# Last head pair of a fused first stage: its sigmoids, scans, exponentials and scalings taken up one or two projection blocks elsewhere

### Which function is being tuned?

```python
h = rmsnorm(x, norm1_w)
p = h @ w_in                                  # 20 blocks of 128 columns
p_rw = p + mu[0] * (prev - p) + mu[1] * (nxt - p)   # token shift, 16 of the blocks
r, k, v, wd, ad, gd = split(p_rw);  p_pool = rest of p
kk = normalise(k * k_k);  g = sigmoid(gd) @ g_up
for d in (0, 1):                              # two directions
    decay = exp(-c * sigmoid(w0[d] + tanh(wd) @ w_up[d]))   # cumulated by a scan in chunks of 64
    a = sigmoid(a0[d] + ad @ a_up[d])
    kd = k * (1 + (a - 1) * k_a)
    o += wkv7_scan(r, decay, kd, v, kk, a, reverse=(d == 1))
    bonus += sum(r * kd * r_k) * v
pooled: window sums of p_pool, then a small product
```

### What was edited?

The tables alone change. `middle(16)`, `middle(17)`, the last pair's `sigmoids` and its `exponentials` move by one or two blocks on ScalarE; `shift(17)`, `behind(3)` and `term(2)`, `term(3)` move by one on VectorE. No operation is added or removed.

```diff
-SCALAR_MIDDLE = {..., 16: (15,), 18: (16,), 22: (17, 19)}
+SCALAR_MIDDLE = {..., 16: (15,), 17: (16,), 18: (17,), 22: (19,)}
-SCALAR_SIGMOIDS = {8: (0,), 11: (1,), 13: (2,), 19: (3,)}
-SCALAR_EXPS = {9: (0,), 12: (1,), 14: (2,), 20: (3,)}
+SCALAR_SIGMOIDS = {8: (0,), 11: (1,), 13: (2,), 17: (3,)}
+SCALAR_EXPS = {9: (0,), 12: (1,), 14: (2,), 18: (3,)}
-VECTOR_SHIFT = {..., 17: (16,), 19: (17,), 21: (19,)}
+VECTOR_SHIFT = {..., 17: (16,), 18: (17,), 21: (19,)}
-VECTOR_BEHIND = {10: (0,), 13: (1,), 16: (2,), 20: (3,)}
-VECTOR_TERM = {12: (0,), 15: (1,), 21: (2, 3)}
+VECTOR_BEHIND = {10: (0,), 13: (1,), 16: (2,), 19: (3,)}
+VECTOR_TERM = {12: (0,), 15: (1,), 20: (2, 3)}
```

More of the change, by code:

```diff
@@ L554 @@
 TENSOR_BONUS = {22: (0, 1, 2, 3)}
-SCALAR_MIDDLE = {2: (0, 1), 3: (3,), 4: (4,), 5: (5,), 7: (6, 7), 9: (8,), 10: (9, 10), 14: (13,), 15: (14,), 16: (15,), 18: (16,), 22: (17, 19)}
+SCALAR_MIDDLE = {2: (0, 1), 3: (3,), 4: (4,), 5: (5,), 7: (6, 7), 9: (8,), 10: (9, 10), 14: (13,), 15: (14,), 16: (15,), 17: (16,), 18: (17,), 22: (19,)}
 SCALAR_KK = {3: (0,), 5: (1,), 7: (2, 3)}
-SCALAR_SIGMOIDS = {8: (0,), 11: (1,), 13: (2,), 19: (3,)}
-SCALAR_EXPS = {9: (0,), 12: (1,), 14: (2,), 20: (3,)}
+SCALAR_SIGMOIDS = {8: (0,), 11: (1,), 13: (2,), 17: (3,)}
+SCALAR_EXPS = {9: (0,), 12: (1,), 14: (2,), 18: (3,)}
 SCALAR_GATE = {11: (0,), 13: (1,), 14: (2,), 15: (3,)}
 SCALAR_MIX = {5: (0,), 15: (1,), 19: (2,), 22: (3,)}
-VECTOR_SHIFT = {2: (0,), 3: (1, 3), 4: (4,), 6: (5,), 7: (6, 7), 9: (8, 9), 13: (10,), 14: (13,), 15: (14,), 16: (15,), 17: (16,), 19: (17,), 21: (19,)}
+VECTOR_SHIFT = {2: (0,), 3: (1, 3), 4: (4,), 6: (5,), 7: (6, 7), 9: (8, 9), 13: (10,), 14: (13,), 15: (14,), 16: (15,), 17: (16,), 18: (17,), 21: (19,)}
 VECTOR_SCAN = {8: (0,), 11: (1,), 14: (2,), 17: (3,)}
```

### What does the profiler show before the change?

The page is one execution under the profiler, slowest core; times in us unless marked ns, Lnnn a source line. Parts: engine busy times, 40 slices in busy tenths (PEclk is TensorE's granted clock), DMA queues, the critical chain, the costliest instruction groups (busy, mean ns, idle before and its releaser), DMA issues. The chain is left out here.

```text
span 3142.8 us, 43381 instructions
## 1 busy us (share of the span) xinstructions
PE 2707.5 (86%) x15390; PEld 1726.2 (55%) x15390; DVE 1793.3 (57%) x3556; ACT 1130.5 (36%) x2631; POOL 730.9 (23%) x598
## 2 busy tenths in 40 slices
PE   8868889777788878788877878998999999899988
PEld 6658868332233333233322237887766667678876
DVE  7755468667766666666644546443266744554422
ACT  5533332343443434343433333221135355322221
POOL 0200010454444544544555530000010000000000
PEclk9989999998999999999999999999999999999999
DMA  4110032899999999999999973333131211232231
GB/s 152 59 56 4 4 123 94 343 415 393 394 398 420 411 420 397 421 415 413 408 420 420 420 327 99 94 94 117 39 113 61 61 61 58 84 94 94 80 129 46
DMA packets 117033, 679.66 MB, mean 216 GB/s; under 512 B 12952, under 2 KB 16664, under 8 KB 49176
## 3 DMA queue, kind: packets, MB, share of 16 engines
q0 software_dynamic: 73728, 536.90, 41.5%
q1 hardware_dynamic: 42008, 138.70, 13.5%
q10 hardware_dynamic: 1152, 2.10, 0.2%
HBM read 672.40 MB, written 7.86 MB: 216 GB/s over the span
## 5 line engine op out<-in xcount | busy, mean ns | idle before, releaser
L1926 PE MATMUL expert_total<-uv_rows,h 128*128 128x512 f32 x2048 | 1017.2, 638 | 266.7 <-ACT h L2021 263.1
L2205 DVE CUSTOM_DVE_ANT_0 uv_rows<-uv_rows,h_tok 128x1024 f32<-128x1024 f32 x512 | 622.0, 1226 | 488.5 <-DMA uv_rows<-in_peer_uv,expert_ids 485.8
L1926 PEld LDWEIGHTS expert_total<-uv_rows,h 128*128 128x128 f32 x2048 | 384.2, 200 | 895.8 <-issue 547.2
L1867 POOL DMA_INDIRECT uv_rows<-in_peer_uv,expert_ids x512 | 643.8, 1257 | 637.4 <-PE expert_total L1926 528.6
L2016 ACT ACTIVATE expert_acts<-expert_dots 128x1 f32<-128x1 f32 x512 | 103.7, 203 | 686.8 <-DVE expert_dots L2205 679.2
L261 PE MATMUL ffn_in_out<-ffn_h_hi,ffn_in_w_hi 128*128 128x512 f32 x704 | 281.4, 400 | 14.9 <-DVE ffn_in_w_lo L346 14.9
L262 PE MATMUL ffn_in_out<-ffn_h_lo,ffn_in_w_hi 128*128 128x512 f32 x704 | 280.0, 398 | 0.0
L263 PE MATMUL ffn_in_out<-ffn_h_hi,ffn_in_w_lo 128*128 128x512 f32 x704 | 279.9, 398 | 0.0
L338 DVE TENSOR_TENSOR ffn_in_w_lo<-ffn_in_w,ffn_in_w_hi 128x1024 fp32r<-128x1024 f32 x86 | 105.4, 1225 | 213.9 <-ACT ffn_in_w_hi L289 213.8
L2021 ACT ACTIVATE h<-const_sb,expert_weights 128x128 f32<-128x128 f32 x512 | 205.5, 401 | 16.7
L289 ACT CAST ffn_in_w_hi<-ffn_in_w 128x1024 fp32r<-128x1024 f32 x86 | 90.1, 1048 | 262.5 <-PE ffn_in_out L263 254.6
(11 more groups left out here) (438 smaller groups left out, 3981.3 us busy)
## 6 DMA issues: line engine op xcount, KB each, us to landing
ffn_in_w<-in_ffn_w_in SPq DMA_DIRECT2D x86, 512.0 KB, 3.5
mix_w<-in_w_in SPq DMA_DIRECT2D x39, 512.0 KB, 3.5
ffn_out_w<-in_ffn_w_out SPq DMA_DIRECT2D x14, 1408.0 KB, 6.1
w_in<-in_w_in SPq DMA_DIRECT2D x19, 512.0 KB, 3.6
uv_rows<-in_peer_uv,expert_ids POOLq DMA_INDIRECT x512, 12.3
wq_w<-in_peer_wq SPq DMA_DIRECT2D x15, 512.0 KB, 3.6
w_out_w<-in_w_out SPq DMA_DIRECT2D x16, 256.0 KB, 2.9
branches_w<-in_w_branches SPq DMA_DIRECT2D x15, 256.0 KB, 2.6
```

The source lines that it names most:

```text
L1867: nc.gpsimd.indirect_dma_start(out=uv[:, first + j].rearrange("p a d -> p (a d)"), out_offset=None, in_=uv_tab, in_offset=bass.IndirectOff ...
L1926: mm = nc.tensor.matmul(total[:, t % 2, half], diag[:, b], v[:, b, half * T:(half + 1) * T], start=False, stop=False)
L2205: a.tensor_tensor_reduce(out=u[:, b], in0=u[:, b], in1=h_tok[:, t], scale=1.0, scalar=0.0, op0=ALU.mult, op1=ALU.add, accum_out=dot[:, b:b ...
```

### How fast was the old version?

| What | Value |
| --- | --- |
| time, median of 3 | 3134.15 us |
| profiled execution: time, and its span in the trace | 3144.57 us, 3142.8 us |
| end of the last projection block (block 19) on TensorE | 153.3 us |
| last work of the first stage (VectorE) | 180.8 us |
| first matmul of the recurrence | 184.2 us |
| TensorE busy, granted clock, 140 to 160 us | 13.24 us, 0.96 |
| the same, 160 to 180 us | 9.35 us, 0.59 |
| the same, 180 to 200 us | 12.20 us, 0.77 |
| the same, 200 to 220 us | 17.00 us, 0.91 |
| the same, 220 to 240 us | 17.10 us, 1.00 |

### What was predicted before the run?

VectorE's order sets the first stage's end: its 10.99 us wait for ScalarE's sigmoids delays the scan and whole tail. 10.9 - 1.4 = 9.5 us off 3134.15 us gives about 3124.6 us, range 3119.5 to 3129.5 us.

### Did it help?

The edit hardly moved the run time (-0.25%).

The changed kernel takes 3126.5 us (median of 7 runs, 3120.09 to 3132.96) against 3134.15 us in 7 runs of the kernel before (3127.37 to 3138.07): 7.65 us less. The ratio is 0.9975 with a 95% interval of 0.9963 to 0.9986, which is 4.4 to 11.6 us faster. The forecast was 3124.6 us, in a range of 3119.5 to 3129.5 us.

What follows compares the result with a forecast made beforehand.

Steps and rivals of the forecast that it cites:

- The scan can start 10.9 us earlier: VectorE, end of first stage: last pair's scan starts at about 143.2 us instead of 154.07 us, 10.9 us earlier.
- The exponentials end before VectorE's pooling sums: ScalarE, last pair: exponentials end near 152 us, before VectorE has finished the pooling sums, so `behind` does not wait.
- The projections on TensorE do not move: TensorE, first stage: projections keep their times, since what they wait for on VectorE lies ahead of the scan.
- GpSimd's work beside the scan costs 1.4 us: VectorE's scan beside GpSimd: 3.83 us against 2.38 us for the later one, so 1.4 us is taken off.
- The moves of term, shift(17) and the bonuses cancel: VectorE, end of first stage: the small moves of `term`, `shift(17)` and the bonuses cancel, adding nothing to the sum.
- The recurrence could pay it back at a lower clock: TensorE, recurrence start: clock 0.5 makes matmuls 20 us longer, about 3144.6 us; rated low, chance of slower 0.04.

### Why was the prediction right, and which term was too small?

The forecast was 3124.6 us, and 3126.5 us were measured. The main cause: VectorE waited 10.99 us for the last pair's sigmoids, which ScalarE took only after block 19 though TensorE's products for them had been ready since block 17 (block 19 is the last projection block). With the sigmoids after block 17 that wait is gone. Shown both ways: moving this one entry alone cut the stretch from ScalarE's cast after block 17 to VectorE's last piece from 41.47 to 34.60 us (whole change: 32.61 us), and putting the sigmoids back after block 19 in the changed kernel, with the exponentials that need them and all else left as changed, restored a wait of 10.99 us and 41.22 us.

- *The scan can start 10.9 us earlier.* Right. It started 14.72 us behind that cast before (139.35 to 154.07 us) and 3.77 us behind it after (137.88 to 141.65 us): 10.95 us. The price assumed for ScalarE, a middle step, a table load and a sigmoid, is what the trace shows, with the load at 1.28 us. The Trainium skill ("ScalarE: Activation LUTs", What ACT_TABLE_LOAD costs) gives 1283 ns for the load, which agrees, and a further 1380 ns or so for draining the engine at a switch; here the middle step ended at 139.55 us, the load began at 139.56 us and the sigmoid at 140.86 us, so no drain shows and the measurement decides.
- *The exponentials end before VectorE's pooling sums, so the pieces that need them do not wait.* Right: the exponentials ended at 150.9 us and the pooling sums at 156.1 us.
- *The projections on TensorE do not move.* Right: the last of them ended 13.90 us behind the start of that cast before (153.25 us) and 13.89 us after (151.77 us).
- *GpSimd's work beside the scan costs 1.4 us.* The mechanism was right, the size was off: this is the term that was mis-sized. The scans rose from 2.38 to 3.76 us, 1.38 us as assumed, but the two scalings behind them (VectorE's products with `kk`) also ran beside GpSimd and rose from 1.39 to 2.30 us, 0.91 us more. From the scan's start to VectorE's last piece the time grew from 26.75 to 28.84 us, 2.09 us. With GpSimd's four multiplications for the third pair cut to 8 of 512 columns in the changed kernel, the scans took 2.38 us, the scalings 1.40 us and the stretch 2.55 us less, 2.24 us of it in scans and scalings. GpSimd's multiplication beside them rose too, from 1.28 to 2.21 us. A VectorE instruction with two inputs in SBUF contends with a GpSimd instruction that reads SBUF, says the Trainium skill ("SBUF — State Buffer", Who interferes with whom); the trace agrees, on both sides.
- *The moves of term, shift(17) and the bonuses cancel.* Right in sum: from the end of the scalings to the last piece it is 23.07 us before (157.75 to 180.82 us) and 22.93 us after (147.56 to 170.49 us).
- *The recurrence could pay it back at a lower clock; rated low, since TensorE idles less ahead of it.* It did not pay it back, but the reason given does not carry that. TensorE did idle less between the last projection block and the recurrence (13.7 us, 21.5 us before), and the clock over the last 20 us of that was higher (0.72, 0.59 before). Yet the recurrence's own clock over its first three stretches of 10 us was lower, 0.70, 0.81 and 0.85 (before 0.75, 0.93 and 0.90). With the sigmoids alone moved it was the other way round: 0.50 ahead of it, then 0.80, 0.88 and 0.94. From 30 to 200 us behind its start the clock was 1.00 in both kernels, far from 0.5 for 40 us.

The corrected sum is 10.95 - 2.09 = 8.86 us in place of 9.5 us. The measured difference of medians is 7.65 us with an interval of 4.4 to 11.6 us, which holds both; runs cannot tell them apart, only the traces do. That the total came so close to the forecast is therefore in part luck: against 27 later runs of the kernel before (median 3132.49 us) the same median of the changed kernel is 6.0 us less. That the two profiled executions differ by 16.0 us is not the change's doing beyond those 8.86 us as far as the runs show: 1.47 us lie ahead of the moved work, and the recurrence, 2.46 us shorter after the change, ranged from 223.3 to 231.2 us in the five profiles of this case and took 223.9 us where the sigmoids were put back and the old wait with them.

### What carries over to other kernels?

Where each engine works through a fixed order, look for an idle time that ends with another engine's instruction whose inputs were ready long before: the gap between "ready" and "taken" (here 141.2 to 153.3 us) is the most that a move in that other engine's order can give, and here the one entry that opens the wait gave most of the gain (6.87 of 8.86 us). Then ask what ran on other engines in the time that was idle, since the moved work will run beside it; count every instruction that falls beside it, not only the first. Judge so small a gain by a stretch of the trace that starts at a common event, since whole executions of one program scatter by as much (3127.37 to 3138.07 us in seven runs of the kernel before).

### What was not expected of the hardware?

VectorE and GpSimd came close to taking turns: with both working on 128x512 operands, VectorE's instructions started 1.67 us apart (159.36, 161.03 and 162.70 us) where they start 0.60 us apart with GpSimd idle (162.70 and 163.30 us), and GpSimd's took 1.71 us where one took 1.28 us with VectorE idle. Strictly in turn, one of each would take 0.60 + 1.28 = 1.88 us by these rows. The scan is slowed as well, from 2.38 us for two to 3.76 us. The length of the recurrence moved by 8 us between five profiles with the same instructions in it, with no tie to the change that these runs show; its cause stays open.
